# Where the first transposed group of probabilities stands in a half projection

### Which function is being tuned?

```python
def hybrid_mixer(h, pos, w_in, ...):
    proj = h @ w_in                      # q, k, v of all head groups, and the gated channels
    ...
    o_a = dilated_mixture_attention(aq, ak, av)                # 4 heads of 64
    o_b = differential_attention(q1, q2, k1, k2, bv, lam)      # 4 heads, softmax(q1 k1) - lam * softmax(q2 k2)
    o_b = rms_norm(o_b, subln_g, SUBLN_EPS) * (1.0 - lam_init)
    o_c = cb * causal_dwconv(cc * ch, conv_w)
    return jnp.concatenate([o_a, o_b, o_c], axis=-1) @ w_out
```

### What does the change do?

In steps 1 to 7 of the first five units the transposes of the step's first group are issued behind two rows (six matmuls) of the half projection, and no longer ahead of it. In step 0 of unit 0 and in the whole sixth unit they stay where they were.

```diff
--- before.py
+++ after.py
@@ -1439,7 +1439,7 @@
                                 pe.wait_ge(evac_done, first_half + PROJECTED_V[u])
                                 turn_v()
 
-                        inside = i == 0 and 0 < u < FINAL
+                        inside = u < FINAL and (u or i)
                         if not inside:
                             turn_first()
                         if u < FINAL:
```

### What does the profiler show before the change?

How to read it: one execution, slowest core, us unless ns; L and a number is a source line. 1 busy time by engine, 2 the same in 40 slices (tenths; PEclk the granted TensorE clock), 3 DMA queues, 4 the chain that set the end, 5 groups by cost and what they waited for, 6 DMA issues and landing times.

```text
span 2389.6 us, 32302 instructions
## 1 busy us (share of the span) xinstructions
PE 2342.1 (98%) x11340; PEld 1947.9 (82%) x11340; DVE 1651.1 (69%) x2648; ACT 990.9 (41%) x1906; POOL 1308.2 (55%) x893
## 2 busy tenths in 40 slices
PE   7999999999999999999999999999999999999998
PEld 5888888777788888888878888888778888888886
DVE  8644777738677777767795457785586777777776
ACT  4344444425333443434524344443363334333333
POOL 3322333448777777777542232342687777776674
PEclk9999999999999999999999999999999999999999
DMA  9966887321333333332398669742223333333332
GB/s 292 236 151 158 211 199 154 98 65 46 101 94 98 97 95 95 93 97 93 131 284 215 168 156 223 186 106 74 62 67 96 95 97 97 98 100 98 95 96 80
DMA packets 162768, 304.47 MB, mean 127 GB/s; under 512 B 11440, under 2 KB 31024, under 8 KB 162608
## 3 DMA queue, kind: packets, MB, share of 16 engines
q1 hardware_dynamic: 129408, 238.20, 31.9%
q0 software_dynamic: 31616, 62.92, 14.6%
q10 hardware_dynamic: 1584, 1.28, 0.2%
HBM read 292.66 MB, written 135.27 MB: 179 GB/s over the span
## 4 chain that ended last, share of the span: by engine, by line
PE 80%; DVE 11%; POOL 4%; issue 2%; ACT 1%; DMA 1%; DVEq 0%; SPq 0%; POOLq 0%; ACTq 0%
PE ps L1047 11%; PE ps L1049 11%; PE ps L1048 11%; PE ps L1018 7%; PE ps L1020 7%; PE ps L1019 7%; PE ps L1362 5%; PE ps L1125 4%; PE ps L1127 4%; PE ps L1126 4%; DVE k_next L2482 3%; PE ps L1349 3%; PE ps L1336 2%; PE ps L1337 2%; DVE q_next L2073 1%
## 5 line engine op out<-in xcount | busy, mean ns | idle before, releaser
L762 POOL TENSOR_TENSOR w_lo<-more_stage,w_hi 128x512 fp32r<-128x512 f32 x304 | 446.4, 1469 | 196.3 <-ACT w_hi L1818 185.9
L727 POOL CAST w_hi<-stage 128x1024 fp32r<-128x1024 f32 x68 | 73.0, 1074 | 645.8 <-PE ps L1020 575.9
L1018 PE MATMUL ps<-x_hi,w_hi 128*128 128x512 f32 x928 | 373.2, 402 | 3.3 <-DVE x_lo L2214 1.5
L1020 PE MATMUL ps<-x_hi,w_lo 128*128 128x512 f32 x928 | 363.4, 392 | 0.0
L1019 PE MATMUL ps<-x_lo,w_hi 128*128 128x512 f32 x928 | 362.1, 390 | 0.0
L1818 ACT ACTIVATE w_hi<-more_stage 128x512 fp32r<-128x512 f32 x294 | 183.1, 627 | 330.0 <-PE ps L1049 204.9
L1982 DVE TENSOR_TENSOR h<-ps,h 128x512 f32<-128x512 f32 x400 | 252.3, 684 | 39.6 <-PE ps L1127 30.6
L1047 PE MATMUL ps<-T_hi,w_hi 128*128 128x512 f32 x688 | 268.0, 390 | 1.9 <-DVE q_next L2448 1.3
L1049 PE MATMUL ps<-T_hi,w_lo 128*128 128x512 f32 x688 | 267.7, 389 | 0.0
L1048 PE MATMUL ps<-T_lo,w_hi 128*128 128x512 f32 x688 | 267.7, 389 | 0.0
L762 POOL TENSOR_TENSOR w_lo<-stage,w_hi 128x512 fp32r<-128x512 f32 x146 | 200.1, 1371 | 121.6 <-ACT w_hi L1818 115.8
(11 more groups left out here) (281 smaller groups left out, 4960.7 us busy)
## 6 DMA issues: line engine op xcount, KB each, us to landing
summed<-stream SPq DMA_DIRECT2D x40, 1024.0 KB, 10.8
more_stage<-stream SPq DMA_DIRECT2D x128, 256.0 KB, 2.7
stage<-stream SPq DMA_DIRECT2D x52, 512.0 KB, 3.8
more_stage<-summed SPq DMA_DIRECT2D x100, 256.0 KB, 2.6
summed_downs<-stream SPq DMA_DIRECT2D x16, 1280.0 KB, 10.5
summed<-stream POOLq DMA_DIRECT2D x20, 1024.0 KB, 15.2
summed<-summed POOLq DMA_DIRECT2D x20, 1024.0 KB, 12.8
more_stage<-summed_downs SPq DMA_DIRECT2D x60, 256.0 KB, 2.6
```

The lines of the kernel that those rows point to most:

```text
L762: pool.tensor_tensor(block_of(w_lo, n), raw, block_of(w_hi, n).bitcast(f32), ALU.subtract)\
L1018: pe.matmul(out, w_hi[:, s, w], hi, start=start, stop=False)
L1020: return pe.matmul(out, w_lo[:, s, w], hi, start=False, stop=stop)
```

### How fast was the old version?

| | us |
|---|---|
| runs | 2394.18, 2396.36, 3925.22 |
| median | 2396.36 |
| the profiled execution, its own time | 2391.45 |
| its span in the profile | 2389.6 |
| TensorE (PE) busy | 2342.1 (98%) |
| VectorE (DVE) busy | 1651.1 (69%) |
| ScalarE (ACT) busy | 990.9 (41%) |
| GpSimd (POOL) busy | 1308.2 (55%) |

### What was expected?

The prediction took TensorE to set the pace, busy for 2342.1 of 2389.6 us. It summed 2395 + 4.1 (switches) + 2.2 (ScalarE's delay) - 1 (waits for probabilities) = 2400 us, between 2392 and 2409.

### Faster or slower?

The edit hardly moved the run time (+0.32%).

| | us |
|---|---|
| before, median of 10 runs | 2394.58 |
| after, median of 10 runs | 2402.5 (2398.62 to 2405.21) |
| ratio after / before | 1.0032, 95% interval 1.0022 to 1.0042 |
| the profiled execution's span, before and after | 2389.6 and 2400.6 |

The change made the kernel slower by 7.9 us, a third of a per cent: clear of noise, far within 2%. (One run before, of 3925.22 us, lies far outside all others.)

What follows compares the result with a forecast made beforehand.

Steps and rivals of the forecast that it cites:

- switches between float32r and float32: Attention stage, going from transposes back to the projection: about 0.09 us more in each of 46 steps, 4.1 us.
- ScalarE's delay: Exponentials and what follows come about 1.1 us later, mostly hidden; passes through at 2 unit ends, 2.2 us.
- the gain that was counted on: Of TensorE's 1.5 us of waiting for probabilities, in 4 places, perhaps 1 us goes.
- The low case of the forecast: Whole kernel: every wait goes and the switch is free, about 2390 us.

### Why was the prediction right, and where its terms were off?

**What was forecast and what came.** The forecast was a loss of 5.3 us to 2400 us: nothing much to win since TensorE hardly waited, a loss from more switches between float32r and float32, and a loss from ScalarE's delay. Measured were 2402.5 against 2394.6 us, ratio 1.0032 (1.0022 to 1.0042). The direction held, and both causes that were named are at work. But ScalarE's delay reached TensorE at other places than forecast, nearly every term had the wrong size, and the gain that was counted on did not come. The errors in part cancel: that the forecast lies within 2.5 us of the measured time is also luck. The low case of the forecast, about 2390 us, was lower than its own rows allow: 2395 less all of the 1.5 us of waiting is 2393.5.

**The main cause.** It is ScalarE's order in step 6, the term that was put too low. ScalarE works its queue in order, and the first group's copy stands ahead of the next step's exponentials. With the transposes 1.4 us later on TensorE (six matmuls of 0.23), it idled for 1.11 us, and in step 6 two more copies of 1.05 us, for the next q, stand behind the exponentials and ahead of the second group's copy. In unit 3 that copy began at 351.21 with ScalarE busy up to then, where before ScalarE had been idle for 0.77 us ahead of it, and TensorE's products took 2.13 us in place of 1.73. This came once in each unit. With only ScalarE's order changed in step 6, exponentials first, and TensorE's order left as in the changed kernel, the growth of steps 6 and 7 fell from 4.41 to 0.89 us over both layers; with the late transposes in step 6 alone it was 3.87 us and the kernel took 2397.1 us against 2395.25. So about 3.5 us of the 7.15 found in the trace are ScalarE's order: 3.0 us are TensorE's wait for the second group at the ends of units 0 to 3, and 0.5 us came at the ends of unit 4 by way of VectorE. That the copies of q are what makes step 6 the one that waits is read from step 5, where the same copy still had 1.70 us of idle time ahead of it with the change; no run moved the copies of q alone.

**The step that failed there.** The prediction said that a delay of ScalarE by about 1.1 us is "hidden" except where TensorE already waits for the rests of the keys (their low-order parts, which VectorE computes for the next unit), 2 x 1.1 = 2.2 us. The delay itself was nearly right (1.25 us in unit 3, step 6: the exponentials begin 4.89 us after the scores of step 7 and not 3.64). But it passed through at 8 unit ends that had shown no wait, as 0.34 to 0.41 us each: the delay of 1.25 us used up the 0.77 us of idle time ahead of the second copy, and of the 0.48 us that were left 0.40 reached TensorE. And it did not pass through as forecast at the two places with a wait, the ends of unit 4: there that wait was 0.28 us before and 0.20 after, and steps 6 and 7 together grew by 0.27 and not by 1.1, as VectorE was held by GpSimd in either case (last section). A table of waits shows where an engine waits now, not how short a delay would make it wait elsewhere.

**The switches.** The first projection matmul behind transposes is followed after 0.32 us and not after 0.23, and the prediction charged this 0.09 us in the 46 steps that open with products left over from the step before, 4.1 us. With the exponentials put first on ScalarE in step 6, all that is left apart from step 1 of unit 0 and unit 5 is 3.05 us: 0.08 us in each of 26 dilated steps and 0.02 in each of 42 plain ones. In the 24 plain steps without leftover products the return only moves, as forecast. In the 18 plain steps with them it costs its 0.09 us, but nearly all of it is paid back: behind leftover products of 128 columns a projection starts sooner than transposes do. In the kernel before, unit 3, step 6, they stand here:

```profile
339.87 0.60 PE L1362 MATMUL ps<-v_cur,padded 128*128 128x128 f32 x4
```

The transposes follow at 340.31, after 0.44 us. With the change the same products start at 343.83 and the projection at 344.19, after 0.36 us. In dilated steps, with leftovers of 64 columns (unit 1, step 5, before and after), it is 0.84 and 0.81 us, and little comes back:

```profile
179.43 1.00 PE L1362 MATMUL ps<-v_cur,padded 128*128 128x64 f32 x8
180.27 0.61 PE L1349 MATMUL ps<-eye,prob 128*128 128x128 f32 x4
```

```profile
182.03 1.00 PE L1362 MATMUL ps<-v_cur,padded 128*128 128x64 f32 x8
182.84 0.47 PE L1018 MATMUL ps<-x_hi,w_hi 128*128 128x512 f32 x1
```

These edges make about 0.05 us of the 0.10 by which this step grew; the rest is spread over the starts of the matmuls behind them and stays open. The forecast priced one edge of the moved block, and not the edges that it leaves behind. Why the two widths differ was not tried.

**The waits for probabilities.** About 1 us was to go from them; nothing went (1.5 us before, 1.7 after). They lie in step 0 of unit 4 and in unit 5, where the change moves nothing.

**What was not in the sum.** In step 1 of unit 0 the projection now begins without the transposes ahead of it and meets its PSUM bank before VectorE has emptied it. In the second layer it had waited 0.19 us for this before and waits 0.41 now; in the first layer the wait is new:

```profile
76.67 0.47 PE L1018 MATMUL ps<-x_hi,w_hi 128*128 128x512 f32 x1 [0.16 <-DVE q_next L1959]
```

Together with the step's switch, that is 0.26 us in one layer and 0.23 in the other, 0.49 us.

**ScalarE works in order.** ScalarE sat idle for 1.11 us ahead of the copy, up to 346.30, although the input of the first exponentials was ready at 344.45, when VectorE had their top, and did them at once when they were put first. The Trainium skill (PSUM — Partial Sum Buffer, Engine vs sequencer instructions) says that the queues of ScalarE, VectorE and GpSimd are strictly first in, first out; this case's traces agree.

**What the sum should have been.** 3.5 (ScalarE's order in step 6) + 3.0 (switches) + 0.5 (the bank) = 7.0 us, beside 7.15 in the trace and 7.9 in the times. The 0.8 us between the last two lie within the interval of the times, 5 to 10 us.

### What carries over to other kernels?

When a block is moved on the engine that sets the pace, follow its result into the engine that copies it, and write down for each later instruction of that queue how long it sat idle before: what a delay has beyond that idle time can come back, also where the table of waits shows nothing. Look at the one step in which that queue has extra work, here step 6 with the copies of q. And price a moved block by all its edges, those it makes and those it removes, from starts in the trace.

### What did the runs show of the hardware?

**VectorE held by GpSimd.** At the end of unit 4 VectorE's difference of the softmaxes stood in the way of the rests of the keys. Before, first layer:

```profile
412.12 3.48 DVE L2170 SCALAR_TENSOR_TENSOR prob<-prob,factor 128x1024 f32<-128x1024 f32 x1
```

```profile
412.13 2.39 POOL L918 TENSOR_TENSOR mix_for_tables<-h,mix_for_tables 128x1024 fp32r<-128x1024 f32 x1
```

After:

```profile
417.37 1.69 DVE L2167 SCALAR_TENSOR_TENSOR factor<-total_share,vec 128x1 f32<-128x1 f32 x1
419.10 1.28 DVE L2170 SCALAR_TENSOR_TENSOR prob<-prob,factor 128x1024 f32<-128x1024 f32 x1
```

```profile
416.65 2.39 POOL L918 TENSOR_TENSOR mix_for_tables<-h,mix_for_tables 128x1024 fp32r<-128x1024 f32 x1
```

The same operation takes 3.48 us beside GpSimd's and 1.28 behind it, and an operation on one element per partition takes 1.69 us beside it. In unit 3 before the change, with no GpSimd operation beside them, the two take 1.28 and 0.22 us. The times fit VectorE being released when GpSimd ends (414.52 and 419.04), so most of the 1.25 us by which ScalarE's exponentials came later was lost in time that VectorE would have been held anyway. The difference of the softmaxes ended at 415.60 and 420.38, 4.78 us apart, and the scores of step 7 in this unit had started at 405.38 and 409.89, 4.51 us apart: the 0.27 us between the two is the 0.27 by which steps 6 and 7 grew. The Trainium skill (SBUF — State Buffer, Who interferes with whom) says that a VectorE instruction with two SBUF inputs contends with a GpSimd instruction that reads SBUF. The rows agree with their times, though no run here took GpSimd's operation away.

**A short stretch with a lower clock.** In the trace of the kernel with the transposes of step 6 put back to their old place, this window of 10 us in the second layer (window; us; busy us and count of PE, PEld, DVE, ACT, POOL; granted clock; DMA share; GB/s):

```profile
1252.00:1262.00 10.00, 7.87 (x31) 6.15 (x30) 9.24 (x22) 5.05 (x14) 1.46 (x1) 0.83 1.10 263
...
```

From 1258.33 to 1260.47 the matmuls start 0.43 us apart in place of 0.23. This is the lower of the clock's two levels, 1.2 GHz in place of 2.4. TensorE had just waited 1.71 us, up to 1256.96, for one of ScalarE's copies, where it waits for 0.10 to 0.14 us in the other traces. What held ScalarE up there, and whether the wait brought the clock down, was not looked into. This one event is about 3.2 us, nearly half of what the whole change costs: one trace's total is no measure of a change of this size, its stretches are.
